# Small loads moved to ScalarE's queue, residual added in PSUM, and the last norm read from PSUM, in an eight-core decoder trunk

### What is the reference?

```python
def swiglu(h, w_in, w_out):
    gate, up = jnp.split(h @ w_in, 2, axis=-1)
    return (jax.nn.silu(gate) * up) @ w_out
...
    for l in range(DEPTH):            # DEPTH = 2, D_MODEL = 1024, D_FF = 2816
        x = x + 0.5 * swiglu(rmsnorm(x, norm_g[l, 0]), ffn_w_in[l, 0], ffn_w_out[l, 0])
        h = rmsnorm(x, norm_g[l, 1])
        m = conv_heads_mixer(h, ...) if l % 2 == 0 else pool_mixer(h, ...)
        x = x + m
        x = x + 0.5 * swiglu(rmsnorm(x, norm_g[l, 2]), ffn_w_in[l, 1], ffn_w_out[l, 1])
    y = rmsnorm(x, final_norm_g)
```

### What was edited?

The first chunk is laid out in DRAM as two contiguous halves. SyncE begins with it; ScalarE issues x and the gains at the start and the small loads after its first norm. In the late FFNs the second matmul of the FFN accumulates on top of `x2`, which an identity matmul puts into the bank, and the factor 0.5 moves into the copy of the turned hidden values; VectorE copies the bank to `x2`, and leaves that out after the last FFN. The last norm squares the whole bank in one pass and multiplies it by the gain straight from PSUM, behind the square. `y` goes out in two halves, one on ScalarE's queue and one on SyncE's.

```diff
@@ sync
-            def parameters():
-                sp.dma_start(par[:, :], a["par"]).then_inc(par_landed, 16)
-                sp.dma_start(rows[:, :], a["rows"]).then_inc(rows_landed, 16)
-                sp.dma_start(consts[:, :], a["consts"]).then_inc(consts_landed, 16)
-                sp.wait_ge(consts_set, 1)
-                for h in range(2):
-                    sp.dma_start(hist_c[h * ROWS:h * ROWS + HC, :], a["hist_c"][h]).then_inc(hist_c_landed, 16)
...
-            sp.dma_start(x_gains[:, :], a["x_gains"]).then_inc(x_landed, 16)
-
-            sp.dma_start(w[:, slot(0), 0:PAIR // 2], a["early_in"][0][:, 0:PAIR // 2]).then_inc(first_landed, 16)
-            sp.dma_start(w[:, slot(0), PAIR // 2:PAIR], a["early_in"][0][:, PAIR // 2:PAIR]).then_inc(w_landed[slot(0)], 16)
+            sp.dma_start(w[:, slot(0), 0:PAIR // 2], a["first_in"][0]).then_inc(first_landed, 16)
+            sp.dma_start(w[:, slot(0), PAIR // 2:PAIR], a["first_in"][1]).then_inc(w_landed[slot(0)], 16)
             for j in range(1, KF):
-                load(j, a["early_in"][j], PAIR)
-                if j == 3:
-                    parameters()
+                load(j, a["early_in"][j - 1], PAIR)
...
-            sp.wait_ge(y_first, 1)
             sp.wait_ge(y_second, 1)
-            sp.dma_start(a["y"], y).then_inc(stored, 16)
-            sp.wait_ge(stored, 16 * 6)
+            sp.dma_start(a["y"][:, half_cols(1)], y[:, half_cols(1)]).then_inc(stored, 16)
+            sp.wait_ge(stored, 16 * 7)
@@ scalar
                 norm(0)
                 prime(ACT.Silu)
+                parameters()
...
+            def parameters():
+                act.dma_start(par[:, :], a["par"]).then_inc(par_landed, 16)
+                act.dma_start(rows[:, :], a["rows"]).then_inc(rows_landed, 16)
+                act.dma_start(consts[:, :], a["consts"]).then_inc(consts_landed, 16)
+                for h in range(2):
+                    act.dma_start(hist_c[h * ROWS:h * ROWS + HC, :], a["hist_c"][h]).then_inc(hist_c_landed, 16)
...
                     act.activation(hidden_t[:, tiles, :].rearrange("p j t -> p (j t)"), bank(TURN_BANK[t], width),
-                                   ACT.Copy).then_inc(hidden_t_ready, 1)
+                                   ACT.Copy, scale=0.5).then_inc(hidden_t_ready, 1)
...
+            act.dma_start(x_gains[:, :], a["x_gains"]).then_inc(x_landed, 16)
             act.wait_ge(consts_set, 1)
             prime(ACT.Sqrt)
...
-            late_square(FINAL_NORM)
+            act.wait_ge(w_used, CHUNKS)
+            act.activation(squares2, bank(RES_BANK, HALF), ACT.Square,
+                           accum_out=square_sum[:, 0:1]).then_inc(squared2, 1)
             late_root(FINAL_NORM)
             act.wait_ge(r2_ready, FINAL_NORM + 1)
             act.wait_ge(x2g_ready, 3)
             act.activation(y[:, half_cols(0)], x2g[:, half_cols(0)], ACT.Copy, scale=r2[:, 0:1]).then_inc(y_first, 1)
+            act.wait_ge(y_first, 1)
+            act.dma_start(a["y"][:, half_cols(0)], y[:, half_cols(0)]).then_inc(stored, 16)
@@ tensor
+                    if t == 1:
+                        pe.matmul(bank(RES_BANK, HALF), ident, x2, start=True, stop=False)
...
-                                           RES_BANK, j == 0 and s == 0, j == KF // 2 - 1 and s == 1)
+                                           RES_BANK, False, j == KF // 2 - 1 and s == 1)
...
-            late_stat(FINAL_NORM)
+            pe.wait_ge(squared2, 2 * FINAL_NORM + 1)
+            pe.matmul(bank(STAT_BANK, 1), half_sum[:, :], square_sum[:, 0:1], start=True, stop=True).then_inc(stat2_full, 1)
@@ vector
-                for h in range(2):
-                    dve.scalar_tensor_tensor(out=x2[:, half_cols(h)], in0=psum[:, RES_BANK, half_cols(h)], scalar=0.5,
-                                             in1=x2[:, half_cols(h)], op0=ALU.mult, op1=ALU.add).then_inc(x2_new, 1)
+                if f < 2:
+                    for h in range(2):
+                        dve.tensor_copy(x2[:, half_cols(h)], psum[:, RES_BANK, half_cols(h)]).then_inc(x2_new, 1)
...
+            dve.wait_ge(squared2, 2 * FINAL_NORM + 1)
             for h in range(2):
-                times_gain(FINAL_NORM, ROW_FINAL, h)
+                dve.tensor_tensor(x2g[:, half_cols(h)], psum[:, RES_BANK, half_cols(h)],
+                                  spread[ROW_FINAL][:, half_cols(h)], ALU.mult).then_inc(x2g_ready, 1)
             inverse(FINAL_NORM)
```

More of the change, by code:

```diff
@@ L1118 @@
     "hist_c": (2, HC, HALF),
-    "early_in": (KF, P, PAIR), "early_out": (2 * KD, P, DOWN // 2),
+    "first_in": (2, P, PAIR // 2), "early_in": (KF - 1, P, PAIR), "early_out": (2 * KD, P, DOWN // 2),
     "mix_in": (A_UNITS, P, PAIR), "mix_out": (KA, P, PAIR), "pool_w": (P, PAIR),
@@ L1186 @@
     late_out = np.stack([g["ffn_w_out"][0, 1], g["ffn_w_out"][1, 0], g["ffn_w_out"][1, 1]])
+    raw_chunks = in_pairs(early_in[:RAW_FFN], early_in[KF:KF + RAW_FFN])
     shared = {
-        "early_in": np.concatenate([in_pairs(early_in[:RAW_FFN], early_in[KF:KF + RAW_FFN]), *early_rounds]),
+        "first_in": raw_chunks[0].reshape(P, 2, PAIR // 2).transpose(1, 0, 2),
+        "early_in": np.concatenate([raw_chunks[1:], *early_rounds]),
         "early_out": early_out.reshape(KD, P, 2, DOWN // 2).transpose(0, 2, 1, 3).reshape(2 * KD, P, DOWN // 2),
```

### What does the profiler show before the change?

One profiled execution on the slowest core, in us unless ns is written; L12 is line 12 of the kernel. 1 busy time (PEld: TensorE's weight loads), 2 busy tenths in 40 slices (PEclk: granted clock), 3 DMA queues, 4 the chain that ended last, 5 costly groups with the idle time before them and its releaser, 6 DMA issues.

```text
span 477.5 us, 5928 instructions; the slowest of 8 cores (474.4 to 477.5 us)
## 1 busy us (share of the span) xinstructions
PE 385.5 (81%) x2248; PEld 179.9 (38%) x2248; DVE 62.7 (13%) x199; ACT 68.4 (14%) x187; POOL 14.7 (3%) x25
## 2 busy tenths in 40 slices
PE   2998999999968899999977777776665796675765
PEld 2822236999953523323321222122211532132212
DVE  1300000110388610000000100000001300000001
ACT  2100001200457231111200201010100111010101
POOL 1000000000055000000000000000000000000000
PEclk9999999999998578888888888899999899799899
DMA  7999999999999999999999999999999999999991
GB/s 219 316 339 345 340 340 330 320 336 338 345 345 338 338 336 330 345 340 343 334 342 340 339 345 340 339 336 333 327 343 346 343 346 342 332 338 334 333 332 50
DMA packets 24739, 156.28 MB, mean 327 GB/s; under 512 B 2764, under 2 KB 3788, under 8 KB 9992
## 3 DMA queue, kind: packets, MB, share of 16 engines
q1 hardware_dynamic: 24712, 155.90, 97.0%
HBM read 154.99 MB, written 0.91 MB: 327 GB/s over the span
## 4 chain that ended last, share of the span: by engine, by line
SPq 50%; DMA 21%; PE 20%; issue 4%; DVE 3%; ACT 2%; DVEq 0%; ACTq 0%
SPq L342 49%; PE psum L675 8%; PE psum L703 8%; DMA w_sb<-early_in 7%; DMA w_sb<-late_in 7%; DMA w_sb<-late_out 7%; ACT hidden_room_sb L530 2%; DVE taps_sum_sb L1006 1%; PE psum L623 1%; PE psum L648 1%; DVE taps_sum_sb L1001 0%; PE psum L772 0%; PE psum L767 0%; PE psum L605 0%; DVE norm_room_sb L911 0%
## 5 line engine op out<-in xcount | busy, mean ns | idle before, releaser
L703 PE MATMUL psum<-w_sb,norm_room_sb 128*64 128x512 f32 (+2 forms) x640 | 155.7, 628 | 35.3 <-DMA w_sb<-late_in 28.2
L703 PEld LDWEIGHTS psum<-w_sb,norm_room_sb 128*64 128x64 f32 x640 | 50.2, 151 | 131.9 <-issue 127.1
L703 PE MATMUL psum<-w_sb,hidden_room_sb 128*64 128x512 f32 x260 | 68.3, 651 | 25.3 <-DMA w_sb<-late_out 25.1
L648 PE MATMUL psum<-w_sb,norm_room_sb 128*32 128x512 f32 (+1 forms) x576 | 54.7, 523 | 3.2 <-DMA w_sb<-early_in 3.2
L703 PEld LDWEIGHTS psum<-w_sb,hidden_room_sb 128*64 128x64 f32 x260 | 19.4, 144 | 71.1 <-issue 71.0
L675 PE MATMUL psum<-hidden_room_sb,w_sb 128*128 128x96 f32 x352 | 39.7, 275 | 0.0
L675 PEld LDWEIGHTS psum<-hidden_room_sb,w_sb 128*128 128x128 f32 x352 | 39.5, 192 | 0.4 <-issue 0.4
L648 PEld LDWEIGHTS psum<-w_sb,norm_room_sb 128*32 128x32 f32 x576 | 19.2, 109 | 37.3 <-issue 34.1
L1068 DVE SCALAR_TENSOR_TENSOR w_sb<-psum,r_sb,norm_room_sb 128x512 f32<-128x512 f32 (+1 forms) x9 | 6.4, 706 | 161.0 <-PE psum L703 126.1
L623 PE MATMUL psum<-x_room_sb,w_sb 128*128 128x96 f32 x96 | 13.1, 300 | 9.1 <-DMA w_sb<-early_in 9.1
L563 ACT ACTIVATE norm_room_sb<-psum,r_sb 128x512 f32<-128x512 f32 (+1 forms) x9 | 5.9, 652 | 97.6 <-PE psum L703 97.6
(11 more groups left out here) (94 smaller groups left out, 132.2 us busy)
## 6 DMA issues: line engine op xcount, KB each, us to landing
w_sb<-late_in SPq DMA_DIRECT2D x48, 1024.0 KB, 34.0
w_sb<-late_out SPq DMA_DIRECT2D x31, 1024.0 KB, 31.2
w_sb<-early_in SPq DMA_DIRECT2D x21, 1024.0 KB, 30.4
w_sb<-late_in SPq DMA_DIRECT2D x24, 768.0 KB, 32.0
w_sb<-early_out SPq DMA_DIRECT2D x16, 704.0 KB, 26.6
w_sb<-mix_in SPq DMA_DIRECT2D x10, 1024.0 KB, 29.6
w_sb<-mix_out SPq DMA_DIRECT2D x4, 1024.0 KB, 33.3
w_sb<-late_out SPq DMA_DIRECT2D x3, 512.0 KB, 29.8
```

Source lines behind the costliest of these rows:

```text
L648: mm = pe.matmul(psum[s * GROUP:(s + 1) * GROUP, EARLY_BANK[t] + g, 0:2 * width], xn[:, k, g * GROUP:(g + 1) * GROUP], w[:, slot(c), at + ...
L703: mm = pe.matmul(psum[half_rows(h), b, 0:rhs[h].shape[-1]], lhs[h], rhs[h], start=start, stop=stop)
```

### What were the times without the change?

| | before |
|---|---|
| median of 3 runs | 476.39 us |
| the profiled execution: span of the slowest core | 477.5 us |
| spans of the eight cores | 474.4 to 477.5 us |
| PE busy | 385.5 us (81%) |
| DVE busy, ACT busy | 62.7 us (13%), 68.4 us (14%) |
| DMA queue q1 (the loads and stores) | 155.90 MB, 97.0% of 16 engines |
| HBM read, written | 154.99 MB, 0.91 MB, 327 GB/s over the span |
| granted TensorE clock, slowest core | 0.908 |

### What was expected?

The stream of weights was taken to bound the kernel, so only its start, bytes and what follows its end count: 476.4 - 0.3 (head) - 0.55 (norm) - 0.1 (store) = 475.45, so 475.5 us, 8 in 10 between 474.3 and 476.8.

### Faster or slower?

The edit hardly moved the run time (-0.31%).

The changed kernel takes 474.97 us (median of 20 runs, 473.9 to 476.88), the kernel before 476.61 us (20 runs beside them). The ratio is 0.9969, with a 95% interval of 0.9961 to 0.9976: 1.64 us, or 0.3%, faster. The profiled execution has a span of 472.4 us on its slowest core, against 477.5 us before. Those 5.1 us are not the gain. Both are single executions, and in the one of before the last bank was filled at 471.37 us on core 0 and at 468.44 us on core 1. The medians of many runs carry the comparison.

A forecast was written before the change was run, and what follows sets the result against it.

The forecast's parts named there:

- The stream of weights bounds the kernel and the added matmuls are free: Whole span: DMA engines about 97% busy at 315 to 345 GB/s; one identity matmul per late FFN costs nothing.
- The head: Start: first chunk issued 0.4 us earlier, small loads off SyncE's queue; gain 0.3 us, between -0.3 and 1.2.
- The early SiLUs: Early FFNs: ScalarE issues small loads after 17.9 us for about 3 us, delaying the SiLUs; slack absorbs it.
- The norm: Tail: no 0.52 us wait for the add, one longer square saves perhaps 0.2, later gain products; sum 0.55 us.
- The store: End: y's store took 2.8 us from issue to end; halves on two queues may give 0.1 us.
- The way to the other side: x_gains and first half land late, ScalarE's late SiLUs delay the stream through the ring: about 477.6 us; slower overall 0.12.

### Why was the prediction right on the direction, and short on the size?

The main cause of the measured 1.64 us is the tail, the stretch from the first instruction that reads the last filled PSUM bank to the end of the core. It fell from 6.43 to 4.88 us (medians of the eight cores), so 1.55 us. Three terms make it up, each read from runs that differ in one part:

| | tail without | tail with | gain |
|---|---|---|---|
| instruction fetch moved off the store of y | 6.43 (before) | 5.68 (new head alone) or 5.67 (six empty waits) | 0.75 us |
| last norm from PSUM, residual in PSUM | 5.68 | 5.21 (whole change but one store) | 0.47 us |
| y in two halves | 5.21 | 4.88 | 0.33 us |

In the table, "new head alone" is the kernel before with only x and the small loads on ScalarE's queue and the first chunk in contiguous halves. The kernel before and the changed kernel (6.43 and 4.88) were traced on one chip, the others on two more. What bears out the terms within a chip is the mean span of the eight cores against the kernel before on the same chip, which moved by about as much as the tail: -0.9 us with the new head alone (tail -0.75), -0.8 with the six waits (-0.76), -1.3 with the whole change but one store (-1.22), -1.8 with the whole change but the old head (-1.57), +1.3 with the halves alone (+1.25).

The fetch is half of the gain. How the other 0.80 us divides between norm and halves depends on the order. With the halves first, in the kernel before with the six waits, they give 5.67 - 5.55 = 0.12 us, and the norm then gives 5.55 - 4.86 = 0.69 us (4.86 is the whole change with the old head). The difference is a delay in two kernels, the changed kernel and the same with one store: there ScalarE begins to scale its half of y 0.42 to 0.44 us after the inverse of the norm is ready, on all eight cores, and 0.15 us after it in the other runs. A single store waits for that half and pays; with two stores the other half is already on its way. In these two kernels ScalarE's fetch comes within 0.25 us of the last issue of a store. Whether the two are connected was not tested.

- **The stream of weights bounds the kernel and the added matmuls are free: right.** Mean span less tail, which is about when the last bank is filled, stays put. On one chip it was 480.9 - 6.43 = 474.5 us before, 474.4 us with the whole change but one store, 474.2 us with the whole change but the old head. Slices of a fortieth of the span move 313 to 354 GB/s after the change. Before they moved 320 to 346 (the prediction read 315 to 345, and nothing hangs on it).
- **The head (small loads off SyncE's queue), forecast at 0.3 us: too much.** By the same subtraction the new head alone gives 474.5 - 474.3 = 0.2 us, about the scatter of such a difference, and with the old head put back into the changed kernel it is 474.2 us, no later. TensorE's first matmul did start earlier, at 8.11 instead of 8.90 us (medians), but compute is not what the end waits for. The Trainium skill, page "DMA: Bandwidth & Descriptors", section "Issuing engines are not separate DMA queues", says that DMAs issued by several engines run on the same DMA engines and save only the issue time. This trace agrees: the first fortieth of the span moved 219 GB/s before and 217 after.
- **The early SiLUs, forecast late by ScalarE's DMA issues: wrong, without a cost.** On core 1 the issues end at 16.48 us, and the first SiLU, at 17.23 us, waits for VectorE. That is 2.31 us earlier than before on this core. Over the eight cores the median is 18.20 in place of 18.56 us, and three cores are later.
- **The norm, forecast at 0.55 us (no wait for the add, one square, gain products later): right in mechanism and nearly in size.** It is worth 0.47 or 0.69 us, by the order above. On core 1 the inverse is ready 2.54 us after the bank before and 1.80 us after it in the changed kernel, 0.74 us less: one square of 0.60 us and its readout in place of two of about 0.4 us behind an add. The later gain products on VectorE, for which the prediction took time off, end at 468.47 us, ahead of the inverse at 468.57, and cost nothing. What took 0.28 us back is the late start of ScalarE's scaling, which nobody forecast.
- **The store, forecast at 0.1 us for its two halves: this is the step that failed.** The halves were about right beside the old norm, 0.12 us. But the prediction took the 2.8 us from issue to end for the price of the store itself, and put at nothing that this price would fall. From the last issue to the end it took 3.10 us on the median core before and 2.06 us after. Most of that is no property of the store or of its halves. With the same single store of y and only six empty waits added to ScalarE's program it took 2.33 us. Before, a fetch of 8192 B of instructions fell among the store's packets on every core, 0.9 to 1.0 us behind the issue, and the packets then ended in a trickle at 20 GB/s for 0.8 us (core 1). With the waits, or with the six DMA issues of the new head, it falls 1.2 to 1.5 us ahead of the issue; in the changed kernel it falls at ScalarE's issue, ahead of the bytes of its half. What the profile lists as q14 instruction packets, 0.0% of the engines, was the largest term of the change.
- **The halves are not safe by themselves.** Alone in the kernel before they made it slower, 485.96 against 484.27 us (ratio 1.0032): ScalarE's issue of its half took 2.51 us, and the fetch started 0.9 us into it. With six empty waits, which put the fetch ahead, the issue took 0.38 us, and the tail went from 7.68 to 5.55 us. A fetch near an issue is not enough, though: in the changed kernel it starts 0.0 to 0.2 us into the issue, which takes 0.38 us. What makes the difference stays open.
- **The way to the other side, a late x that reaches the stream through the ring: did not come.** x landed 2.65 us later on core 1 and the first matmul was still earlier; on core 3 the first matmul was 0.72 us later (8.43 against 7.71), and that core ended at 472.2 us, among the others (470.7 to 472.4).

So the time lies in the range (474.97 us in 474.3 to 476.8), but the forecast gain of 0.95 us fell 0.7 us short of the measured 1.64: the head was put 0.1 us or more too high, norm and halves together at 0.65 us in place of 0.80, and the 0.75 us of the fetch were not seen. That the time is in the range is in part luck: the range allowed the head up to 1.2 us, and the head gave 0.2; the gain came from elsewhere.

That the fetch belongs to ScalarE's program is shown by the waits, which were added there alone. That it slows the store by sharing a DMA engine with some of its rows is argued from the trickle, not shown. The full change was not run with its fetch moved back onto the store. With the old head put back the full change has no fetch in its tail at all and the same tail, 4.86 us, so there it is the rest of the change, which alters ScalarE's program too, that keeps the fetch off the store. No part of the change aimed at the fetch, so this half of the gain is luck too.

### What carries over to other kernels?

Measure a change of the last microseconds as a stretch from a fixed event to the end, per core: here it agreed within 0.5 us on all cores of an execution, and within 0.22 us in all runs but one, where spans scattered by 1.4 to 5.4 us. When a change adds or takes away instructions on an engine, look where its instruction fetches fall, above all beside the last store; a handful of empty instructions tells whether a gain or loss is the change's own. A part that loses alone may win with its neighbours for that reason, so time it with the padding before it is dropped. And take parts out in more than one order before a gain is divided among them: here the halves of y were worth 0.12 or 0.33 us.

### What did the runs show of the hardware?

- With an instruction fetch of 8192 B among its packets the last store, 256 KB, took 3.10 us from issue to end; with the fetch moved ahead by six empty waits on ScalarE it took 2.33 us.
- ScalarE's DMA issue of its half of y, with a fetch starting 0.9 us into it, took 2.51 us; with the fetch moved ahead of it by six empty waits it took 0.38 us. Where the fetch fell 0.0 to 0.2 us into the issue, it took 0.38 us as well. The Trainium skill, page "Runtime: NRT & Kernel Launch", section "Instruction fetch mechanics", says that the fetch is hidden behind the issue of instructions. The case of the early fetch agrees; the issue of 2.51 us does not, and the measurement decides. The same section has blocks of 16 KiB, and this trace shows fetches of 8192 B on q14 beside larger ones on q8 (18 packets, 0.29 MB).
- The Trainium skill, page "DMA: Bandwidth & Descriptors", section "Queues, rings and completion order", puts the refill on the runtime's row 14. The trace agrees for the fetches told of here: the profile lists them as q14 instruction. It lists others, 0.29 MB in the changed kernel, as q8 instruction.
